# Low parts of hidden units 0 to 7 made by GpSimd instead of VectorE, ahead of the down projection

## The edit

The low parts of parts 0 and 1 (units 0 to 7) are issued on GpSimd, behind its work on the plain units and ahead of its sums of the output's squares. VectorE leaves them out. Its low part of part 2 waits until both are counted, so that the count that TensorE waits on rises in the order of the parts.

```diff
         t = self.part(x)
         dve.wait_ge(self.hidden_high, x + 1)
+        if x == 2:
+            dve.wait_ge(self.hidden_rest, 2)
         dve.tensor_tensor(self.raw_rest[:, t], self.raw[:, t], high[:, t].bitcast(F32), ALU.subtract)\
            .then_inc(self.hidden_rest, 1)
...
         q.make_second(dve, p - 1)
         q.make_first(dve, p - 1)
-        q.hidden_left(dve, self.high, 0)
         cut(0)
-        q.hidden_left(dve, self.high, 1)
         q.combine_up(dve, p)
         q.hidden_left(dve, self.high, 2)
         q.combine_gate(dve, p)
...
         for n in range(PLAIN):
             self.evac(pool, self.ps, n % RING, n // RING, self.ready)
+        for x in range(2):
+            self.pairs.hidden_left(pool, self.high, x)
         pool.wait_ge(mid.summed, 2)
         end.clear(pool)
```

## What the kernel has to compute

```python
D_MODEL = 1024
D_FF = 2816
def swiglu(x, w_gu, w_down):
    a, g = jnp.split(x @ w_gu, 2, axis=-1)
    return (jax.nn.silu(a) * g) @ w_down
...
hp = hp + rms_norm(swiglu(rms_norm(hp, nw[2]), ffn_w_gu[layer], ffn_w_down[layer]), nw[3])
```

## The kernel as it stood

| | |
|---|---|
| time, median of 3 runs (lowest to highest) | 1585.52 us (1583.79 to 1587.44) |
| profiled execution: time; span | 1584.0 us; 1582.3 us |
| TensorE, VectorE, ScalarE, GpSimd busy | 95%, 62%, 44%, 24% of the span |
| low parts of the hidden state (L921) | 12 on VectorE, 2.32 us for 128x2080, 1.24 us for 128x1040 |
| layer 1: VectorE's weight cut between the low parts of parts 0 and 1 | from 1430.55, 1.62 us |
| layer 1: GpSimd, 1420.30 to 1454.30 | 0.00 us busy |
| TensorE's wait for the last combination | 1.3 us in each layer |

### One profiled run, no edit

How to read it: one execution, slowest core, us unless ns; L and a number is a source line. 1 busy time by engine, 2 the same in 40 slices (tenths; PEclk the granted TensorE clock), 3 DMA queues, 4 the chain that set the end, 5 groups by cost and what they waited for, 6 DMA issues and landing times. The chain is left out here.

```text
span 1582.3 us, 38029 instructions
## 1 busy us (share of the span) xinstructions
PE 1502.5 (95%) x15386; PEld 1407.0 (89%) x15386; DVE 980.2 (62%) x1627; ACT 697.1 (44%) x1318; POOL 378.7 (24%) x399
## 2 busy tenths in 40 slices
PE   8999988999899999999998999999799999999996
PEld 7999965666698999999997898899798999999995
DVE  6333037676648887775257677686538888875145
ACT  4111035666634455554245343334345355555242
POOL 0002316777332100000024334343024100000012
PEclk9999899999999999999999999999899999999998
DMA  8887988877431323223253334343240322323252
GB/s 282 282 259 257 370 342 293 269 259 239 165 113 40 108 81 106 100 89 139 90 170 98 108 82 136 107 130 113 74 140 28 121 81 81 108 99 129 92 166 90
DMA packets 84255, 238.80 MB, mean 151 GB/s; under 512 B 17997, under 2 KB 20735, under 8 KB 78673
## 3 DMA queue, kind: packets, MB, share of 16 engines
q1 hardware_dynamic: 77632, 220.23, 41.4%
q0 software_dynamic: 3552, 11.55, 2.0%
q10 hardware_dynamic: 2898, 4.61, 0.9%
HBM read 217.81 MB, written 23.77 MB: 153 GB/s over the span
## 5 line engine op out<-in xcount | busy, mean ns | idle before, releaser
L1465 PE MATMUL layer_ps<-layer_h_two,layer_w 128*128 128x260 f32 x1792 | 295.3, 287 | 15.2 <-DVE layer_h_two L1327 9.5
L1465 PEld LDWEIGHTS layer_ps<-layer_h_two,layer_w 128*128 128x128 f32 x1792 | 256.5, 191 | 18.1 <-DVE layer_w L1323 9.8
L1318 DVE TENSOR_TENSOR layer_w<-ring,layer_w 128x1408 fp32r<-128x1408 f32 (+1 forms) x74 | 111.4, 1506 | 177.0 <-ACT layer_w L1190 176.9
L447 PE MATMUL layer_ps<-layer_x_hi,layer_w 128*128 128x260 f32 x960 | 169.2, 288 | 3.5 <-DVE rec_f L2718 1.5
L1465 PE MATMUL layer_ps<-layer_h_one,layer_w 128*128 128x260 f32 x704 | 170.4, 283 | 0.0
L2437 POOL TENSOR_SCALAR arena<-arena 128x128 f32<-128x128 f32 (+3 forms) x128 | 137.4, 1091 | 61.2 <-DVE arena L2553 61.2
L562 POOL TENSOR_TENSOR squares_summed<-squares_summed,layer_squares 128x260 f32<-128x260 f32 (+1 forms) x24 | 22.9, 955 | 532.7 <-ACT layer_squares L1213 532.7
L447 PEld LDWEIGHTS layer_ps<-layer_x_hi,layer_w 128*128 128x128 f32 x960 | 135.0, 188 | 7.0 <-issue 5.9
L1190 ACT ACTIVATE layer_w<-ring 128x1408 fp32r<-128x1408 f32 (+1 forms) x74 | 93.8, 1268 | 101.1 <-PE layer_ps L1465 101.1
L1465 PEld LDWEIGHTS layer_ps<-layer_h_one,layer_w 128*128 128x128 f32 x704 | 120.4, 188 | 0.1
L1465 PE MATMUL layer_ps<-layer_x_hi,layer_w 128*128 128x260 f32 x640 | 108.9, 287 | 3.9 <-DVE layer_x_lo L625 3.9
(11 more groups left out here) (429 smaller groups left out, 3532.4 us busy)
## 6 DMA issues: line engine op xcount, KB each, us to landing
ring<-in_w_down SPq DMA_DIRECT2D x48, 704.0 KB, 4.1
ring<-in_w_pairs SPq DMA_DIRECT2D x20, 1024.0 KB, 4.9
ring<-in_hgrn_w_in SPq DMA_DIRECT2D x32, 512.0 KB, 6.5
arena<-in_cache_cmp SPq DMA_DIRECT2D x55, 256.0 KB, 5.3
ring<-in_w_gu SPq DMA_DIRECT2D x24, 512.0 KB, 3.5
ring<-in_nsa_w_in SPq DMA_DIRECT2D x21, 512.0 KB, 4.8
layer_x_lo_twin<-in_w_pairs SPq DMA_DIRECT2D x10, 1024.0 KB, 4.9
kv_slot<-in_slc_kv SPq DMA_DIRECT2D x32, 256.0 KB, 4.2
```

Source lines behind the costliest of these rows:

```text
L447: last = pe.matmul(ps[j][:, h, 0:TH], wt[:, s % 2, a], xt[:, x, h * TH:(h + 1) * TH], start=(sub == 0 and k == 0 and part == 0), stop=(sub ...
L1318: dve.tensor_tensor(self.w_lo[slot][:, 0:kcs * P], c.ring[:, s, 0:kcs * P], self.w_hi[slot][:, 0:kcs * P].bitcast(F32), ALU.subtract).then ...
L1465: mm = pe.matmul(bank[:, h, 0:TH], wt[slot][:, a], xt[:, x, COLS[h]], start=start and part == 0, stop=stop and part == 2)
```

## Timing with the edit

Change in run time: +1.1%.

The changed kernel took 1600.3 us (median of 4 runs, 1596.74 to 1609.71) against 1584.65 us for the kernel before (4 runs): a ratio of 1.0108 with an interval of 1.0079 to 1.0137, so slower by some 17 us, or 15.65 us between the medians. Its profiled execution took 1599.26 us, with a span of 1597.6 us. The lines of layer 1 follow; layer 0 shows the same picture.

What follows compares the result with a forecast made beforehand. TensorE was taken to bound the kernel (95% busy), waiting for VectorE where the change acts. A 4.5 us delay in each of two layers, 9 us in all, took 1585.5 us to 1594 us, range 1589 to 1599 us.

Steps and rivals of the forecast that it cites:

- the cuts of parts 0 and 1 were not what TensorE waited for: End of each layer's paired units: two 2.32 us cuts leave VectorE, neither on the chain of waits to the down projection.
- its own other input: VectorE's cut of part 2, before the change: VectorE was through the earlier cuts early enough to start when this input allowed.
- GpSimd's 4.7 us for a cut of 128x2080: GpSimd's moved cuts: 0.75 us for 260 elements and 1.31 us for 520, carried on to about 4.7 us for 2080.
- the rival, GpSimd as fast as VectorE: GpSimd's cuts take 2.3 us, second done by 1434.5, time stays at 1585.5 us; chance 0.05 for within 0.2%.
- GpSimd and VectorE take turns: Layer 1's cuts: GpSimd until 1433.0, VectorE's weight cut until 1434.6, GpSimd until 1439.3; without turns, 1437.7.
- A combination 4.5 us later in each layer: Before the down projection: the cut of part 2 starts at about 1439.4 instead of 1434.94, delaying the last combination behind it.
- this delay goes into the end as it is, 9 us for two layers: TensorE at the down projection has nothing else to do, so 4.5 us per layer reaches the end, 9 us in all.
- The sum: Whole kernel: 4.5 us later in each of two layers, 9 us in all, giving 1594 us from 1585.5 us.
- The range of 1589 to 1599 us: Whole kernel's time: range around the predicted 1594 us, with chance 0.93 for slower.
- the later weight cuts on VectorE keep enough room: VectorE's weight cuts after the delayed combination: they still have enough room to cost nothing more.

## Looking back

### Why the prediction got the direction and missed the size

The main cause of the measured loss: GpSimd's two cuts, together with VectorE's weight cut, which takes turns with them, hold VectorE's cut of part 2 back, and the last combination of the pairs, which opens the down projection, stands behind that cut on VectorE. TensorE idles 5.49 us instead of 1.26 us in each layer, and the clock granted to it falls to half for the next 6 us. From the last carry of the pairs to the first square of the output, a layer takes 26.27 and 26.54 us instead of 19.68 us: 13.45 us of the 15.65 us between the medians (1600.3 against 1584.65 us). Of the 13.45 us, 8.46 us are the later combination and 4.99 us the half clock. With the combination put ahead of the held cut, and GpSimd's cuts kept, the stage was back at 20.2 us and the kernel took 1589.93 us, against 1586.02 us for the kernel before.

- **That the cuts of parts 0 and 1 were not what TensorE waited for, so that moving them gains nothing: right, with no room to spare.** Before the change, in layer 1, VectorE's cut of part 1 ended at 1434.55, and what came next on VectorE, the combination of the up products, waited for ScalarE's last carry, which ended at 1434.57. So the cut of part 2 stood behind that carry; the prediction named its own other input instead, the high part, which was ready at 1434.29. After the change VectorE stood idle for 4.13 us at that place.
- **GpSimd's 4.7 us for a cut of 128x2080, drawn from its times for 260 and 520 elements: right.** The first cut took 4.69 us, which rules out the rival, GpSimd as fast as VectorE. The Trainium skill ("GPSIMD Engine Reference", section "Elementwise — side-by-side cycle accounting") has GpSimd about half as fast as VectorE in a two-input elementwise instruction; the trace agrees, with 4.69 against 2.32 us.
- **That GpSimd and VectorE take turns: right.** The weight cut of 1.62 us had a record of 4.47 us, and with VectorE's wait for GpSimd's count taken out, the cut of part 2 started 4.1 us before GpSimd was through, but ended 2.19 us after it, and the kernel still took 1598.44 us. The Trainium skill ("SBUF — State Buffer", sections "Who interferes with whom" and "Terms") says that a VectorE instruction with two inputs in SBUF contends with a GpSimd instruction that reads SBUF, and that the loser is blocked, not slowed; these times agree.
- **A combination 4.5 us later in each layer: right, within 0.3 us.** TensorE's wait grew from 1.26 to 5.49 us, by 4.23 us.
- **That this delay goes into the end as it is, 9 us for two layers: this step failed.** The sum had no term for the clock. TensorE kept 1.00 (2.4 GHz) through the wait of 1.26 us before the change. In the changed kernel the granted clock fell to 0.50 (1.2 GHz) during the wait of 5.49 us and stayed there until 5 to 6 us after work began again, in both layers. That added 2.36 us in layer 0 and 2.63 us in layer 1, 4.99 us in all, and 8.46 + 4.99 us is the 13.45 us lost in the two stages. The Trainium skill ("TensorE: Matmul & The Clock Gate", section "What's actually happening") says that the clock has two states, 1.2 GHz idle and 2.4 GHz busy; the windows show both levels. The kernel before already held such a fall: behind a wait of TensorE of 4.25 us that ended at 424.88, ahead of another product, its granted clock was 0.50 from 426 to 428, so the term could have been read before the change. Two runs show and size it. With TensorE kept busy through the wait by 44 matmuls that nobody reads, the clock stayed at 1.00, the stage took 23.97 us, 4.87 us less over both layers, and the kernel 1596.0 us. With no cut on GpSimd, but the combination held back by idle work of VectorE (a wait of 6.23 us), the clock fell in the same way and the kernel took 1600.28 us.
- **The range of 1589 to 1599 us: missed by 1.3 us.** Its upper end lay 5 us above the sum, and nothing in the sum stood for the clock. With the clock's 4.99 us added the sum would have come to about 1599 us; what is left is less than the 2 us told of below the list.
- **That the later weight cuts on VectorE keep enough room: right in the changed kernel**, where the wait at the combination is the one that grew.

About 2 us of the measured difference are not in the two stages. In the profiled execution the stretch between them is 2.47 us longer (700.13 against 697.66 us), with a granted clock of 0.97 in one window of 50 us, 1192 to 1242, where the kernel before had 1.00. The length of this stretch doesn't go with the loss in the stages: it was 697.83 us with only the wait for GpSimd's count taken out, and 702.49 us with 44 unread matmuls in each of TensorE's two waits, which kept the clock at 1.00 in both stages. Whether any of it belongs to the change stays open.

### What to carry to other kernels

Moving work off a busy engine helps only if what stands behind it on the critical engine can start sooner: look at what the new owner must hand back, and which instruction stands behind that in program order. Here the cheaper question was the order on VectorE, since the 0.4 us combination that TensorE waited for stood behind a 2.3 us cut it didn't need; whether that order alone makes the kernel before faster was not run. And when a change lengthens TensorE's idle stretch, look in the trace before for what the granted clock does behind stretches of that length, and add it to the sum: here 2.4 to 2.6 us for a wait that grew from 1.26 to 5.49 us.

### What the runs showed of the hardware that was not expected

In every kernel that had them (the changed one and two of the runs), waits of TensorE of 5.2 to 6.25 us ahead of the down projection brought the granted clock to 0.50, and waits of 0.62 to 1.59 us there left it at 1.00; nothing in between was run at that place. In the windows it reached 0.50 only in the last 2 us of the wait, and 5 to 6 us of matmuls followed at that level, so the half clock was paid mostly in matmuls.

The length of one wait doesn't settle it elsewhere. Around three short waits in a row (1.14, 0.65 and 0.17 us, the last one ended at 1203.80) the changed kernel's clock fell, to a mean of 0.90 from 1202 to 1204 and to 0.50 from 1204 to 1206; around the same waits (1.14, 0.66 and 0.17 us, the last one ended at 1196.06) the kernel before kept 1.00.

VectorE's record of an instruction that is blocked by GpSimd includes the blocked time (4.47 us for 1.62 us of work, 6.29 us for 2.32 us), so its busy share counts waiting as work. Removing the semaphore wait ahead of such an instruction turned 4.13 us of idle time into a longer record and moved TensorE's wait only from 5.49 to 5.22 us.
